# Spreading of the gates: the low parts of the early expert rows made on GpSimd instead of VectorE

### What is the reference?

```
q  = (xn @ peer_wq)                        # 8 heads, 256 wide
v1, i1 = top_k(q[..., :128] @ keys[0].T, 16);  v2, i2 = top_k(q[..., 128:] @ keys[1].T, 16)
top_s, pos = top_k(v1[:, None] + v2[None, :], 16)   # 16 of 256 pairs, in each head
e  = i1 * 128 + i2 at pos                  # 128 experts for each token
g  = softmax(top_s)
out = sum over the 128 picks of g * gelu(xn . peer_u[e]) * peer_v[e]
```

### Which lines change?

VectorE's program in `spread_gates` loses the low parts. GpSimd gets a program in this block that makes the fourteen low parts in the same order, row n + 6 for each finished row n, with the same waits (high part made, ring place free) and with no order against the one-hots. All other programs are as before.

```diff
-                def low_ahead(i):
-                    if i < EARLY:
-                        early.low(dve, i)
-                    elif i < EARLY + 2 * LIVE:
-                        rows.first_low(dve, early, i - EARLY)
                 for i in range(NBATCH):
                     batch(i, i % 2)
-                    for n in finished(i - 1) if i >= 1 else []:
-                        low_ahead(n + EARLY_RING)
-                for n in finished(NBATCH - 1):
-                    low_ahead(n + EARLY_RING)
+
+            @block.gpsimd
+            def _(pool):
+                for i in range(NBATCH):
+                    for n in finished(i):
+                        row = n + EARLY_RING
+                        if row < EARLY:
+                            early.low(pool, row)
+                        elif row < EARLY + 2 * LIVE:
+                            rows.first_low(pool, early, row - EARLY)
```

### Where does the old version spend its time?

How to read it: one execution, slowest core, us unless ns; L and a number is a source line. 1 busy time by engine, 2 the same in 40 slices (tenths; PEclk the granted TensorE clock), 3 DMA queues, 4 the chain that set the end, 5 groups by cost and what they waited for, 6 DMA issues and landing times. The chain is left out here.

```text
span 2884.5 us, 54358 instructions
## 1 busy us (share of the span) xinstructions
PE 2700.4 (94%) x21301; PEld 1682.1 (58%) x21301; DVE 2055.9 (71%) x3797; ACT 1274.5 (44%) x2188; POOL 847.5 (29%) x609
## 2 busy tenths in 40 slices
PE   8998999988999999999989999978989989999998
PEld 4454466555677777777754656654666664444443
DVE  6574289997888888888876357765677764777742
ACT  4664244487333333333342147755555543433321
POOL 0672455500544444444420132213222221000000
PEclk9998999999999999999989999989999999999999
DMA  4006655576999999999943332123111125522321
GB/s 151 30 1 204 213 168 171 174 268 250 388 391 369 359 369 361 364 359 365 341 154 93 103 99 67 43 67 126 37 59 39 37 71 194 208 88 88 117 81 51
DMA packets 278543, 513.34 MB, mean 178 GB/s; under 512 B 19473, under 2 KB 166545, under 8 KB 276433
## 3 DMA queue, kind: packets, MB, share of 16 engines
q1 hardware_dynamic: 234576, 367.04, 37.5%
q0 software_dynamic: 36864, 134.23, 12.3%
q10 hardware_dynamic: 6912, 9.44, 0.9%
HBM read 445.05 MB, written 65.60 MB: 177 GB/s over the span
## 5 line engine op out<-in xcount | busy, mean ns | idle before, releaser
L1965 PE MATMUL banks<-gated_hi,v_hi 128*128 128x384 bf16 (+2 forms) x1536 | 335.0, 273 | 1.4 <-DVE gated_lo L1941 1.4
L1965 PE MATMUL banks<-gated_lo,v_hi 128*128 128x384 bf16 (+2 forms) x1536 | 335.0, 273 | 0.0
L1965 PE MATMUL banks<-gated_hi,v_lo 128*128 128x384 bf16 (+2 forms) x1536 | 335.0, 273 | 0.0
L1803 POOL DMA_INDIRECT gathered_u<-in_u_rows,first_tile_rows x128 | 170.8, 1335 | 434.0 <-DVE gathered_dots L1913 287.1
L1808 POOL DMA_INDIRECT gathered_v<-in_v,first_tile_rows x128 | 164.5, 1285 | 117.5 <-DVE x_tokens L1905 97.2
L1965 PEld LDWEIGHTS banks<-gated_hi,v_hi 128*128 128x128 bf16 x1536 | 150.3, 98 | 57.2 <-issue 1.8
L1561 PE MATMUL banks<-act_hi,u_hi 128*128 128x384 bf16 x512 | 167.6, 327 | 5.8 <-ACT gelu L1861 5.8
L1905 DVE SCALAR_TENSOR_TENSOR x_tokens<-gathered_v,gathered_weights,x_tokens 128x1024 f32<-128x1024 f32 x128 | 164.0, 1281 | 6.0 <-DVE gathered_weights L1896 2.8
L1254 PE MATMUL banks<-act_hi,u_hi 128*128 128x384 bf16 x512 | 167.1, 326 | 1.0 <-PEq L1328 1.0
L1561 PE MATMUL banks<-act_hi,u_lo 128*128 128x384 bf16 x512 | 167.7, 328 | 0.0
L1561 PE MATMUL banks<-act_lo,u_hi 128*128 128x384 bf16 x512 | 167.6, 327 | 0.0
(11 more groups left out here) (630 smaller groups left out, 7507.6 us busy)
## 6 DMA issues: line engine op xcount, KB each, us to landing
shared_room<-in_u SPq DMA_DIRECT2D x128, 512.0 KB, 8.2
shared_hi<-in_v SPq DMA_DIRECT2D x64, 512.0 KB, 10.4
shared_lo<-in_v SPq DMA_DIRECT2D x64, 512.0 KB, 6.6
gate_tables<-gate_piece SPq DMA_DIRECT2D x12, 2048.0 KB, 7.3
gate_group<-gate_tables SPq DMA_DIRECT2D x32, 768.0 KB, 7.7
late_raw<-in_ffn_up SPq DMA_DIRECT2D x22, 1024.0 KB, 7.7
gelu_early_rows<-early_gelu SPq DMA_DIRECT2D x32, 384.0 KB, 8.3
early_gelu<-early_gelu_columns ACTq DMA_DIRECT2D x48, 192.0 KB, 3.5
```

The costliest lines, as they stand in the source:

```text
L1803: pool.indirect_dma_start(gu[:, n % GROUP, :], None, u_table, bass.IndirectOffsetOnAxis(ap=rows.index[:, 0, n:n + 1], axis=0)).then_inc(gu ...
L1965: m = pe.matmul(ps[:, bank, to:to + width], v[:, j, cols], w[:, j, tok:tok + width], start=start and n == 0 and to == 0, stop=stop and n = ...
```

### What were the times without the change?

| | |
|---|---|
| median of three runs | 2887.26 us |
| the profiled execution, whole | 2886.3 us |
| its span, first to last instruction | 2884.5 us |
| mean granted TensorE clock | 0.979 of full speed |
| TensorE matmuls busy | 2700.4 us (94%) |
| VectorE busy | 2055.9 us (71%) |
| ScalarE busy | 1274.5 us (44%) |
| GpSimd busy | 847.5 us (29%) |

### Did it help?

Run time stayed within half a per cent, up by 0.39%.

The changed kernel took 2898.04 us, the median of six runs (2895.16 to 2903.80); the kernel before took 2887.29 us in six. The ratio is 1.0039, with a 95% interval of 1.0027 to 1.0050: slower by 10.8 us. The forecast was 2898.1 us. The profiled execution took 2898.65 us, with a span of 2896.9 us.

A forecast was written before the change was run, and what follows sets the result against it. VectorE's work up to its last `gated`, then some 14 us of TensorE, was taken to bound the stage. -15.0 + 25.8 = +10.8 us on 2887.3 gave 2898.1 us, range 2892 to 2903 us.

The forecast's parts named there:

- The bound of the stage: VectorE's chain to its last `gated`, then some 14 us of unchanged TensorE work; moving that end moves the kernel's end equally.
- The removed term: Thirteen low parts of 1.15 us each leave VectorE's path in the stage: -15.0 us.
- The added term: Fourteen low parts on GpSimd cost VectorE 1.84 us each, a figure taken from `pick_experts`: +25.8 us.
- The path: VectorE from first one-hots to last `gated`: 137.6 us instead of 126.8, +10.8 us.
- The whole: Kernel time: 2887.3 + 10.8 = 2898.1 us.
- What would show each step: Signs in the changed profile: GpSimd low parts of 2.1 to 3.3 us, longer VectorE instructions, TensorE's wait about 37 us.
- The absolute marks: Times in the changed profile: last `gated` ends near 716.4 us, next stage starts near 730.6 us.
- The clock: A granted-clock dip in TensorE's last 14 us of the stage would cost 1.7 us; dips during VectorE's path are hidden.
- That the engines don't meet: Rival for this stage: VectorE loses nothing to GpSimd, path 15.0 us shorter, 2872.3 us; chance 6%.
- That they meet in part: Rival for this stage: VectorE loses 0.92 to 1.4 us for each low part, 2885 to 2892 us; chance 8%.
- That VectorE loses the whole 2.13 us: Part of the stage's third rival: +14.8 us; with or without the clock dip, 2900 to 2904 us; chance 11%.

The follow-up runs named there:

- e6_tail: Kernel before, nothing on GpSimd; VectorE makes the low parts of rows 64 to 67 after its last `gated`: 2883.44 us, ratio 0.9988.
- e9_late: Kernel before, with the low parts of rows 64 to 67 on GpSimd, started after VectorE's last `gated`: 2882.07 us, ratio 0.9986.
- e1_tiny: Changed kernel, with each of the fourteen GpSimd low parts made over 8 of its 1024 columns: 2870.43 us, ratio 0.9944 to the kernel before.
- e2_extra: Kernel before, all low parts on VectorE, plus fourteen unused differences of the same size on GpSimd: 2915.50 us, ratio 1.0103.
- e10_next: Changed kernel, but GpSimd waits for the next batch's `gated` before each low part: 2896.89 us, ratio 1.0038 to the kernel before.

### Why the prediction came out, by its steps

**The bound of the stage.** That the end of VectorE's last `gated` moves everything behind it held: TensorE's part behind it was 14.14 us before and after, and 14.14 or 14.15 us in e6_tail, e9_late and e1_tiny, where the path became shorter. Only in e2_extra did it grow, to 15.79 us, with the clock.

**The removed term, -15.0 us.** Three low parts less gave -3.4 us (e6_tail) for -3.5 computed. All thirteen less, in e1_tiny, gave -13.9 us of path; of the 1.1 us lacking, 0.6 are one wait of VectorE for TensorE early in the stage, and the rest was not sought.

**The added term, +25.8 us.** 1.83 us for each in the changed kernel for 1.84 from the stage before it. This was the step that decided the sign, and it came from rows in which the same two instructions had already met.

**The path.** 137.65 us for 137.6; the stage 10.84 us longer for 10.8.

**The whole.** 2898.04 us for 2898.1. That these agree to 0.1 us is luck: single runs of this kernel range over 8.6 us, and the profiled span grew by 12.4 us, of which 10.84 are the change.

**What would show each step.** Fourteen low parts on GpSimd from 2.18 to some 3.1 us, from 578.86 to 712.9: as said. TensorE's wait for `one_hots_gated`: 33.4 + 4.6 = 38.0 us for about 37. Two batches with a low part between them, 610.58 to 617.07 = 6.49 us for 6.5. The greatest duration of 3.1 us was said of lines 1661, 1662 and 1665, and this missed: only line 1665 was held. The prediction had not followed in which instruction of a batch the high part arrives. For thirteen of the fourteen GpSimd starts during the second one-hots (once only in their last 0.2 us, at 632.67), so that its turn comes between these and `gated`; the second of the first batch follows the first one and holds the second `gated`. For the sum it made no difference, as e10_next shows the loss to be nearly the same on the one-hots.

**The absolute marks** missed by the earlier start of the stage: last `gated` 715.14 us instead of 716.4, next stage 729.28 instead of 730.6.

**The clock.** A dip in TensorE's last 14 us was held possible at 1.7 us. There was none in the changed kernel (granted 1.00 from 712 to 729 us). The price was right: the dip of e2_extra cost 15.79 - 14.14 = 1.65 us. Within the stage the clock was a little lower. The window from 583 to 705 us of the changed kernel, with the columns of the earlier trace rows:

```profile
583.00:705.00 122.00, 90.06 (x953) 67.30 (x951) 121.28 (x86) 92.62 (x107) 33.95 (x12) 0.96 0.68 247
```

The granted clock is 0.96, a mix of mostly 2.4 with some 1.2 GHz, where the same window had 0.99 before. It fell four times instead of once, the last time from 704 to 712 us, just ahead of the last batch, so that the stage's end was missed by little. VectorE is busy 121.28 of the 122 us and hides the dips.

**The rivals.** That the engines don't meet is out by e2_extra, and by the pairs of 4.18 us. That they meet in part is out, as each of the fourteen cost its 1.8 us. That VectorE loses the whole 2.13 us is out by 0.3 us for each: the rule of the Trainium skill ("SBUF — State Buffer", "Who interferes with whom") that the second to come is blocked for the whole instruction would have given +14.8 us. The runs agree that the second to come waits, and with the kind of GpSimd's instruction; the length lost is the instruction less 0.2 to 0.3 us (1.83 of 2.13, 0.84 of 1.04).

### What carries over to other kernels?

Before work is moved from VectorE to GpSimd, look in the trace for a stage where the same two instructions already run side by side, and compare VectorE's duration there with its duration alone. Where the two meet as they do here, with GpSimd reading SBUF and VectorE's instructions of two SBUF inputs, the move pays only if the work costs VectorE more time than VectorE loses while GpSimd does it: here 1.15 us were exchanged for 1.83. The memsets tried on GpSimd cost nothing beside such work, and neither did four low parts made after VectorE's last `gated`, where VectorE had nothing to do. The cheaper move was just that: to put four of the instructions behind the last one that somebody waits for (-3.4 us of stage), on either engine.

### What did the runs show of the hardware that was not expected?

- GpSimd's memsets beside VectorE's two-input instructions cost neither engine anything: 28 of 951 or 952 ns, path 126.85 us against 126.81.
- The two engines take turns one for one when both have their next instruction ready: with two low parts queued in the first batch, the pair of `gated` takes 6.10 us, 2.36 and twice 1.87, one low part ahead of each.
- The path of the stage repeats to 0.01 us between two profiles of one kernel (137.65, 137.64), while the rest of the same span differs by 3.3 us.
